# Chunks of four pairs in a feed-forward layer's down product, with four places for weight blocks

## The diff under test

The chunks become (0,1,2,3), (4,5,6,7), (8,9,10) in place of (0,1,2), (3,4,5), (6,7,8), (9,10). `FA` grows from six to eight tiles, a weight tile of the down product from 768 to 1024 columns, and there are three down products in each half instead of four. The places for a pair's weight blocks go from six to four, so that a pair fills all of them. Everything else follows the new chunk numbers.

```diff
-CHUNKS = ((0, 1, 2), (3, 4, 5), (6, 7, 8), (9, 10))
-WIDE = 768
+CHUNKS = ((0, 1, 2, 3), (4, 5, 6, 7), (8, 9, 10))
+WIDE = 1024
+LAST = len(CHUNKS) - 1
...
-        FA = here("FA", [128, 6, 2, 512], FR)
+        FA = here("FA", [128, 8, 2, 512], FR)
...
-        quad_slots = [here(f"quad{i}", [128, 1024])[:, :] for i in range(4)]
-        quad_slots += [place(f"quad{i}", [128, 1024], off=DEC + 1024 * (i - 4))[:, :] for i in (4, 5)]
+        quad_slots = [here(f"quad{i}", [128, 1024])[:, :] for i in range(2)]
+        quad_slots += [place(f"quad{i}", [128, 1024], off=DEC + 1024 * (i - 2))[:, :] for i in (2, 3)]
...
-            for chunk in range(4):
+            for chunk in range(LAST + 1):
...
             if p in {c[0] for c in CHUNKS[1:]}:
-                act.wait_ge(*pe_out.when(("down", name, p // 3 - 1)))
-            activation(FAh[:, f % 6, :], GATE[f % 2][:, :], ACT.Copy).then_inc(*act_out.next(("fa", name, f)))
+                act.wait_ge(*pe_out.when(("down", name, p // 4 - 1)))
+            activation(FAh[:, f % 8, :], GATE[f % 2][:, :], ACT.Copy).then_inc(*act_out.next(("fa", name, f)))
...
             if behind:
                 act.wait_ge(*dve_out.when(("u2", q, p - 1)))
-            elif p >= 3:
-                act.wait_ge(*dve_out.when((w2, p // 3 - 1, 7)))
+            elif p >= 4:
+                act.wait_ge(*dve_out.when((w2, p // 4 - 1, 7)))
...
-            rest(FAl[:, f % 6, :], GATE[f % 2][:, :], FAh[:, f % 6, :], ("fa", name, f))
+            rest(FAl[:, f % 8, :], GATE[f % 2][:, :], FAh[:, f % 8, :], ("fa", name, f))
...
-                    if chunk < 3:
+                    if chunk < LAST:
                         tensor_tensor(y[:, :], psum[(w2, chunk, c)][:, :], RN[:, :], ALU.mult).then_inc(
                             *dve_out.next(("r", w2, chunk, c)))
```

More of the change, by code:

```diff
@@ L2456, in act_pair @@
         def act_pair(name, w2, q, p, behind):
-            first = p == CHUNKS[p // 3][0]
+            first = p == CHUNKS[p // 4][0]
             act.wait_ge(*pe_out.when((q, p, "a11")))
@@ L2503, in act_ffn @@
                     ring.hi(act, w2, c, WIDE * chunk)
-                    if chunk == 3 and after and c:
+                    if chunk == LAST and after and c:
                         act_scaled(after, c - 1, (w2, chunk, c - 1))
             if after:
-                act_scaled(after, 7, (w2, 3, 7))
+                act_scaled(after, 7, (w2, LAST, 7))
         def act_qk():
@@ L2513, in act_qk @@
                     if n == 0:
-                        act_rms("nm", ("f12", 3, 7))
+                        act_rms("nm", ("f12", LAST, 7))
                     if n == 1:
@@ L3479, in dve_gates @@
             dve.wait_ge(*act_out.when(("silu", name, f)))
-            last = f // 2 in CHUNKS[3]
+            last = f // 2 in CHUNKS[LAST]
             for t, c in enumerate(cs):
@@ L3573, in dve_ffn @@
                         dve.wait_ge(*dve_out.when(("r", w2, chunk, c)))
-                    scalar_tensor_tensor(out=XT[:, c, :], in0=y[:, :] if chunk < 3 else psum[(w2, chunk, c)][:, :],
+                    scalar_tensor_tensor(out=XT[:, c, :], in0=y[:, :] if chunk < LAST else psum[(w2, chunk, c)][:, :],
                                          scalar=0.5, in1=XT[:, c, :], op0=ALU.mult, op1=ALU.add).then_inc(
                                              *dve_out.next((w2, chunk, c)))
-                    if chunk == 3 and after and c > 1:
+                    if chunk == LAST and after and c > 1:
                         dve_scaled(after, c - 2)
@@ L4178, in build @@
         for c in range(8):
-            sp.wait_ge(*dve_out.when(("f22", 3, c)))
+            sp.wait_ge(*dve_out.when(("f22", LAST, c)))
             nc.sync.dma_start(outT[:, c, :], XT[:, c, :]).then_inc(*result_out.next(c))
```

## The program it belongs to

```python
D_FF = 2816

def _swiglu(h, w1, w3, w2):
    return (jax.nn.silu(h @ w1) * (h @ w3)) @ w2

x = x + 0.5 * _swiglu(_rms_norm(x, ffn1_norm[layer]), ffn1_w1[layer], ffn1_w3[layer], ffn1_w2[layer])
...
x = x + 0.5 * _swiglu(_rms_norm(x, ffn2_norm[layer]), ffn2_w1[layer], ffn2_w3[layer], ffn2_w2[layer])
```

## The kernel as it stood

| what | value |
| --- | --- |
| time, median of 3 (range) | 2462.24 us (2460.91 to 2466.83) |
| profiled execution, its own time | 2462.75 us |
| its span in the trace | 2461.5 us |
| TensorE (PE) busy | 2382.4 us, 97% of the span |
| VectorE (DVE) / ScalarE (ACT) / GpSimd (POOL) busy | 1588.2 / 1134.8 / 358.2 us |
| chain of waits that ended last | PE 73%, DMA 10%, DVE 10%, ACT 5% |
| copy to `hi` of a pair's block (ACT), each | 1056 ns, 133 times |
| subtraction to `lo` of a pair's block (DVE), each | 1220 ns, 133 times |
| mean granted TensorE clock | 0.989 of full |

### One profiled run, no edit

How to read it: one execution, slowest core, us unless ns; L and a number is a source line. 1 busy time by engine, 2 the same in 40 slices (tenths; PEclk the granted TensorE clock), 3 DMA queues, 4 the chain that set the end, 5 groups by cost and what they waited for, 6 DMA issues and landing times.

```text
span 2461.5 us, 34024 instructions
## 1 busy us (share of the span) xinstructions
PE 2382.4 (97%) x13716; PEld 1916.8 (78%) x13716; DVE 1588.2 (65%) x2344; ACT 1134.8 (46%) x1690; POOL 358.2 (15%) x324
## 2 busy tenths in 40 slices
PE   6999999999999999999999998999999999999999
PEld 4876868677877877777666687989988677889988
DVE  2676676868645767555555677667654677667666
ACT  2424433343445446665555474434353546634333
POOL 0010111202132321111111110100032000201100
PEclk9999999999999999999999999999999999999999
DMA  7315234242446369999999934767542111567763
GB/s 273 116 61 183 89 132 141 91 142 86 137 150 223 114 223 399 424 423 424 423 422 423 373 116 112 172 163 180 114 142 77 44 43 52 155 149 188 170 154 102
DMA packets 127042, 467.83 MB, mean 190 GB/s; under 512 B 17193, under 2 KB 27689, under 8 KB 101152
## 3 DMA queue, kind: packets, MB, share of 16 engines
q1 hardware_dynamic: 91488, 377.42, 41.5%
q0 software_dynamic: 21952, 63.01, 12.0%
q10 hardware_dynamic: 13440, 25.17, 2.8%
HBM read 440.96 MB, written 31.72 MB: 192 GB/s over the span
## 4 chain that ended last, share of the span: by engine, by line
PE 73%; DMA 10%; DVE 10%; ACT 5%; issue 1%; SPq 0%; POOL 0%; ACTq 0%; DVEq 0%; POOLq 0%
PE bank L850 12%; PE bank L852 12%; PE bank L851 12%; DMA pair<-in_ed 8%; PE bank L1616 5%; PE bank L1618 5%; PE bank L1619 5%; DVE HLB L512 2%; PE bank L1442 2%; PE bank L1420 1%; PE bank L1422 1%; PE bank L1421 1%; ACT HLB L501 1%; PE bank L1492 1%; DVE HLB L305 1%
## 5 line engine op out<-in xcount | busy, mean ns | idle before, releaser
L512 DVE TENSOR_TENSOR HLB<-raw,HLB 128x1024 fp32r<-128x1024 f32 (+2 forms) x210 | 251.8, 1201 | 193.3 <-ACT HLB L501 192.7
L850 PE MATMUL bank<-HTh,HLB 128*128 128x512 f32 (+2 forms) x750 | 307.0, 409 | 10.0 <-DVE HLB L512 7.5
L852 PE MATMUL bank<-HTh,HLB 128*128 128x512 f32 (+2 forms) x750 | 290.9, 388 | 0.0
L851 PE MATMUL bank<-HTl,HLB 128*128 128x512 f32 (+2 forms) x750 | 290.0, 387 | 0.0
L501 ACT ACTIVATE HLB<-raw 128x1024 fp32r<-128x1024 f32 (+2 forms) x218 | 209.4, 968 | 122.9 <-PE bank L852 69.8
L501 ACT ACTIVATE HLB<-quad 128x1024 fp32r<-128x1024 f32 x133 | 139.0, 1056 | 145.6 <-PE bank L852 76.2
L512 DVE TENSOR_TENSOR HLB<-quad,HLB 128x1024 fp32r<-128x1024 f32 x133 | 161.1, 1220 | 56.5 <-ACT HLB L501 56.0
L850 PEld LDWEIGHTS bank<-HTh,HLB 128*128 128x128 f32 (+1 forms) x750 | 143.2, 191 | 67.4 <-issue 27.0
L1616 PE MATMUL bank<-HTh,HLB 128*128 128x256 f32 x608 | 171.5, 282 | 9.0 <-ACT tmp L2463 9.0
L1618 PE MATMUL bank<-HTl,HLB 128*128 128x256 f32 x608 | 171.2, 282 | 0.0
L1619 PE MATMUL bank<-HTh,HLB 128*128 128x256 f32 x608 | 170.9, 281 | 0.0
(11 more groups left out here) (672 smaller groups left out, 5905.3 us busy)
## 6 DMA issues: line engine op xcount, KB each, us to landing
quad<-in_q SPq DMA_DIRECT2D x76, 512.0 KB, 5.5
pair<-in_ed SPq DMA_DIRECT2D x32, 1024.0 KB, 25.1
ht_pair<-in_eu SPq DMA_DIRECT2D x31, 1024.0 KB, 24.0
quad<-in_q POOLq DMA_DIRECT2D x57, 512.0 KB, 7.0
raw<-in_wada SPq DMA_DIRECT2D x40, 512.0 KB, 3.9
raw<-in_f SPq DMA_DIRECT2D x48, 384.0 KB, 3.6
raw<-in_eg SPq DMA_DIRECT2D x17, 1024.0 KB, 16.9
pair<-in_eu SPq DMA_DIRECT2D x17, 1024.0 KB, 21.6
```

What stands on the lines that cost most here:

```text
L512: self.nc.vector.tensor_tensor(lo, raw, hi.bitcast(F32), ALU.subtract).then_inc(*self.w_lo.next(n))
L850: mm(bank, ah, bh, start=(start and i == 0), stop=False)
L851: mm(bank, ah, bl, start=False, stop=False)
L852: ins = mm(bank, al, bh, start=False, stop=(stop and i == n - 1))
```

## Timing with the edit

Run time went up by 1.9%.

| | median (range), us | ratio to before, 95% interval |
| --- | --- | --- |
| before, in the same job | 2461.57 (2457.25 to 2466.83) | |
| after | 2506.65 (2502.58 to 2510.27) | 1.0188 (1.0170 to 1.0207) |

The changed kernel is slower by 45.1 us. Its profiled execution took 2502.58 us, the fastest of its four, and its span is 2501.3 us. The first matmul of the first pair whose blocks are summed comes at 1482.40 us in it and at 1488.27 us before, so up to there, where the change does not act, this execution happened to be 5.9 us ahead; from there to the end it is 45.7 us longer.

What follows compares the result with a forecast made beforehand. The prediction took TensorE to set the pace in the feed-forward halves, with no gain from the removed work; 31 us of stalls and 5 us for clock and queues on top of 2462 us gave 2498 us, between 2472 and 2540 us.

Steps and rivals of the forecast that it cites:

- the mechanism: Feed-forward halves: with four places, a pair's chain block loads only after the pair before has read its own into s4.
- What limits the time: Feed-forward halves, inside a chunk: TensorE sets the pace, busy 50.00 of 50 us; removed ScalarE and VectorE work gains nothing.
- The size of the loop: Per pair: load 4.5, s1 7.4, split 2.3, s2 7.4, s4 4.6, issuing 1.5 us: 27.7 us, against 19.7 today.
- the 3 us forecast before the third pair: Third pair of a chunk: 2 us late from the second, plus 8, less about 7 us of split lead.
- The stalls: TensorE waits in chunks of 2, 4, 3 and 3, 4, 3 such pairs: 0 + 11 + 3 + 3 + 11 + 3 = 31 us.
- The lower clock: After stalls, the granted clock drops for a while and VectorE's in-order queues are delayed: 5 us added for both.
- I count no gain: Feed-forward halves: removed copies, subtractions and residual additions lie on ScalarE and VectorE, not full there; matmuls stay the same.

## Afterwards

### Why the prediction was right

The prediction was 2498 us, in a range of 2472 to 2540; 2506.65 us were measured, 45.1 us over before where 36 had been forecast. The direction and the mechanism were right. Two terms were too small, one was missed, and one came out right by two errors that offset each other.

**What limits the time: right.** TensorE was full inside the chunks before, and the work taken off VectorE and ScalarE (44 and 16 instructions fewer) brought no gain that shows beside the waits told below. TensorE's busy time stayed (2382.4 and 2380.9 us).

**The main cause: four places for weight blocks are too few, and of them it is the chain block's place that is missing.** With only the places cut to four and chunks of three pairs kept, the kernel took 2494.9 us, 33 us over before. With chunks of four pairs and six places it took 2456.26 us, less than before; room for the places was made by leaving the `lo` part of the gated features out of the down product, and with that left out and four places it took 2503.78 us. With a fifth place, used in turn with another by the chain block alone, it took 2465.74 us: that one place is worth 38.0 of the 47.5 us. A fifth place for another block was not run; that it is the chain block's which counts rests also on the chain of waits, where its next load starts as s4 lands (4.59 us from 1604.03, the load at 1608.68). So the longer chunks are no cause of a loss by themselves. They raise the cost of four places, from 33 us to 47.5 us, because the lateness adds up from pair to pair in a chunk and is only made good in a down product.

**The size of the loop: near for a last pair, too long for a middle one.** Worked out from durations before as 27.7 us per pair, it measured 23.6 us (pairs 4 to 7) before the third pair of a chunk of four, and 29.2 us before its last. The prediction priced both sums s1 and s2 at 7.4 us, the median of all such sums before; in the middle they took 6.3 and 5.4 us, before the last pair s1 took 10.1 us, because of a collision that the sum didn't hold (below), so the near fit there is luck too. For the second pair it had s2 come 23 us after the s4 of the first, where 27.9 us were measured (1570.22 to 1598.10). These two errors, 5 us too little and 4 us too much, offset each other, so that the 3 us forecast before the third pair (1.34 + 1.66 us measured) is in part luck. Where the third pair is a chunk's last, nothing offsets the first error: in the chunk of pairs 8 to 10 the two steps took 27.3 and 27.5 us (s4 at 1707.93, s2 at 1735.21 and 1762.68), and the stall was 5.0 us.

**The stalls: 31 us were forecast, 41 us measured.** Chunks with two, four and three pairs in this scheme in the first half and three, four and three in the second were to stall 0 + 11 + 3 + 3 + 11 + 3 us. The idle times of TensorE there were 1.6 + 10.4 + 5.0 + 8.5 + 10.4 + 5.0 us. The two chunks with four such pairs came out right in sum. The term mis-sized is the last pair of the others, taken as 3 us (or 0) and up to 8.5 us in truth. The main reason is a part of the loop that wasn't in the sum: just before the last pair's sums, the queue loads four weight tiles of 512 KB for the down product, and s1 then takes 10.1 us and not 6.3. With these tiles held back until s1 had been split, the kernel took 2492.7 us, 14 us less, and the stall of 5.0 us in the first half's last chunk and the one of 8.5 us in the second half's first became 3.5 and 4.2 us. Something of this collision could be seen before the change: from s2 to s4 the last pair of three of the four chunks of three took 7.2 to 7.4 us (1588.07 to 1595.42 in one) where a middle pair took 6.3 us (6.0 us in the fourth), but TensorE did not wait for it.

**The lower clock: 5 us were forecast for it and for queues, about 11 us measured.** After each of the five stalls of 5.0 us and more the granted clock was about half for some 5 us: 26 matmuls ran in 5.3 us where 45 fit at the 0.118 us between two at full clock, which loses 2.2 us, five times. The matmuls there stand 0.213 us apart, which fits 1.2 GHz in place of 2.4. The Trainium skill, on the page "TensorE: Matmul & The Clock Gate" (section "Part 1: The HAM clock gate"), says that the clock has these two levels and falls to the lower one after idling; the trace agrees.

**A gain was missed: 4 to 6 us.** "I count no gain" was wrong. Before, each half ends with a chunk of two pairs, and TensorE waited 1.8 us twice for the last gated features at the head of its down product: it has only two of the four tiles to multiply while the last two are being made. With three pairs it has four of six, and the wait is gone. Chunks of four pairs with six places show the whole of it, 2456.26 us against 2461.98 us before in the same job. 3.7 us of these 5.7 are in the two waits. Some 1.6 us more are the low clock that followed the second of them: in the kernel before eight matmuls in a row from 2439.59 us on stand 0.43 us apart in place of 0.23, and with six places such a stretch is not there. The small rest wasn't isolated.

The terms nearly close. There are 41.0 us of stalls and 11 us of low clock. Off go the 3.7 us, a wait of 2.0 us at the start of the second half, and the low clock that had followed this wait and the second of the other two (some 1.6 us each). That makes 43 us, against the 45.7 us by which the profiled execution is longer from the first of these pairs on, and 45.1 us between the medians. The 2 to 3 us that are missing were not placed.

### What to carry to other kernels

Count how long a place is really held, from its load through every DMA that reads or writes it to the last split, and compare that loop with the time in which the fast engine uses up one set: if it is longer, each further round without a break adds the difference, and one more place is best tried for the block with the longest loop, as here it gave back most of the loss. Shortening the number of places and lengthening the run between breaks are two halves of one trade and have to be priced together. When a latency that was hidden comes onto the path, its neighbours in the DMA queues come with it, so price it by its worst case in the trace and not by its median.

### What the runs showed of the hardware

DMAs that add, issued from GpSimd, took longer the more plain loads from the other queue were in flight. Of two sums s1 of 512 KB, each issued with a second sum, one landed after 6.3 us, while plain loads moved 0.72 MB (1612.5 to 1619 us). The other landed after 10.1 us beside four loads of 512 KB, which themselves took 8.5 us; there plain loads moved 2.54 MB (1638 to 1649 us). Holding the four loads back until s1 had been split moved the slow sum from s1 to s2. The Trainium skill, "DMA: Bandwidth & Descriptors" (section "Issuing engines are not separate DMA queues"), says that DMAs started on different engines run on the same 16 DMA engines and interleave; the two runs agree.

The low clock did not follow the length of a stall alone. In the run with the tiles held back, a stall of 2.9 us left the granted clock at 1.00, one of 3.4 us was followed by 0.50, and one of only 2.4 us (up to 2300.32 us) by 0.58. In the kernel before, of two waits of 1.8 us, the one up to 1782.02 us was followed by 1.00 and the one up to 2438.67 us by 0.61 (2438.60 to 2443.00). The three stretches of the run with the tiles held back:

```profile
1653.50:1658.00 4.50, 3.08 (x24) 2.91 (x24) 4.43 (x7) 2.55 (x4) 0.86 (x1) 1.00 0.82 240
2325.60:2331.00 5.40, 5.32 (x25) 5.35 (x26) 5.27 (x9) 2.70 (x4) 0.88 (x1) 0.50 0.82 231
2300.00:2304.00 4.00, 3.68 (x18) 3.71 (x19) 3.93 (x8) 1.78 (x3) 0.88 (x1) 0.58 0.35 45
```
